# Attention's output projection as three split products, and the router reordered

### Which function is being tuned?

```python
def mla_attention(x, k_nope, k_rope, v, w_q_a, q_norm_g, w_q_b, w_o, cos, sin):
    ...
    o = jnp.moveaxis(o, 0, 1).reshape(bsz, s, MLA_N_HEADS * MLA_V)
    return o @ w_o

def moe_swiglu(x, w_router, b_router, w_gate, w_up, w_down):
    logits = (x @ w_router).astype(jnp.float32) + b_router
    top_val, top_idx = lax.top_k(logits, TOP_K)
    top_w = jax.nn.softmax(top_val, axis=-1)
    gates = jnp.einsum("bsk,bske->bse", top_w,
                       jax.nn.one_hot(top_idx, N_EXPERTS, dtype=jnp.float32))
    out = jnp.zeros_like(x)
    for e in range(N_EXPERTS):
        out = out + gates[..., e:e + 1].astype(x.dtype) * swiglu(x, w_gate[e], w_up[e], w_down[e])
    return out

        mix = mla_attention(h, k_nope, k_rope, v, mla_w_q_a[bi], mla_q_norm_g[bi],
                            mla_w_q_b[bi], mla_w_o[bi], cos, sin)
        h = layer_norm(DN_ALPHA * h + mix, ln_g[layer, 0], ln_b[layer, 0])
        ...
        h = layer_norm(DN_ALPHA * h + ffn, ln_g[layer, 1], ln_b[layer, 1])
```

### What was edited?

The eight units of the output projection go through the split places (each needs ACT and DVE once), the attention output is written as a high and a low part, and each float32 product becomes three products of parts. Four of the eight units are split during the attention, four after it. The projection's order of heads and tiles is new, and tile 0's transposes stand ahead of the last head of tile 1. The router multiplies with the tokens as the stationary operand, 16 and 8 columns wide, tile by tile, which leaves out the transposed logits. The choice, the gather and the first expert's rows are reordered, the residual times ALPHA is written by ACT instead of DVE, and the end forms the scatter matrix from the row numbers, sends the last item's rows out in halves and takes the norm's statistics by halves.

```diff
-S_MOE = S_KVQ + KD
+S_O = S_KVQ + KD
+S_MOE = S_O + AH
...
-        wrt_hi, wrt_lo = sb("wrt_hi", [P, KD, NE], F32R), sb("wrt_lo", [P, KD, NE], F32R)
+        wrt = sb("wrt", [P, KD, 2 * NE], F32R)
+        wrt_hi, wrt_lo = wrt[:, :, 0:NE], wrt[:, :, NE:2 * NE]
...
-            return direct_used, n - R_O + 1
+            return lo_done, n - R_O + S_O - S_Z + 1
...
-            for h, t in tile_by_tile(0, AH):
+            def mixer_rows(h, t):
+
                 if t == 0:
-                    pe.wait_ge(*full(R_O + h))
+                    split_in(S_O + h)
                 for f in range(2):
-                    last = mm(ps[:, 4 + 2 * t + f, :], o_T[:, h, tok(t)], unit(R_O + h)[:, f * 512:(f + 1) * 512],
-                              start=(h == 0), stop=(h == AH - 1))
+                    last = three(ps[:, 4 + 2 * t + f, :], (h_hi[:, h, tok(t)], h_lo[:, h, tok(t)]),
+                                 part(S_O + h, f * 512, (f + 1) * 512), h == 0, h == AH - 1)
                 if t == NT - 1:
-                    last.then_inc(direct_used, 1)
+                    last.then_inc(parts_used, 1)
                 elif h == AH - 1:
                     last.then_inc(tile0_mm, 1)
-            idle_products(3, 9)
-            for t in range(NT):
-                to_channel_major(t, 2)
-
-            turned(4, NE, (wrt_hi, wrt_lo), hT_done, 6 * NT - 1, 4).then_inc(rt_mmT, 1)
-            pe.wait_ge(rt_T_ready, 1)
-            turn_back(4, NE, logits_T).then_inc(rt_mm, 1)
-
-            idle_products(6, 5)
+
+            def router(t):
+
+                for k in range(KD):
+                    if k % 4 == 0:
+                        pe.wait_ge(hT_done, 2 * (2 * NT + t) + k // 4 + 1)
+                    mm(ps[:, 4 + t, 0:2 * NE], h_hi[:, k, tok(t)], wrt[:, k, :], start=(k == 0), stop=False)
+                    last = mm(ps[:, 4 + t, 0:NE], h_lo[:, k, tok(t)], wrt_hi[:, k, :], start=False, stop=(k == KD - 1))
+                last.then_inc(rt_mm, 1)
+
+            for h in range(2):
+                mixer_rows(h, 0)
+                mixer_rows(h, 1)
+            for h in range(2, AH):
+                mixer_rows(h, 0)
+            for h in range(2, 7):
+                mixer_rows(h, 1)
+            to_channel_major(0, 2)
+            mixer_rows(7, 1)
+            idle_products(3, 3)
+            router(0)
+            idle_products(3, 6)
+            to_channel_major(1, 2)
+            router(1)
+            idle_products(6, 3)
             pe.wait_ge(chosen_done, 1)
-            mm(ps[:, 5, 0:NE], stri[:], chosen[:, 0, :], start=True, stop=True)
-            group(ps[:, 5, NE:2 * NE], [(stri[:], chosen[:, 1, :]), (ones[:], chosen[:, 0, :])])
-            mm(ps[:, 5, 2 * NE:3 * NE], ones[:], chosen_sum[:], start=True, stop=True).then_inc(pos_mm, 1)
+            mm(ps[:, 5, 2 * NE:4 * NE], stri[:], chosen[:].rearrange("p t e -> p (t e)"), start=True, stop=True)
+            mm(ps[:, 5, 4 * NE:6 * NE], ones[:], chosen[:].rearrange("p t e -> p (t e)"), start=True, stop=True)\
+                .then_inc(pos_mm, 1)
 
...
                                  [(h_tok[:, t, k * P:(k + 1) * P], pick[:, t, :]) for t in range(NT)])
+                    if k == 3:
+                        last.then_inc(gat_half, 1)
                 last.then_inc(m_gat, 1)
...
+            pe.wait_ge(gates_done, 1)
             slot_rows(0)
...
-                down_moe(NC - 1)
-
-            pe.wait_ge(last_pick, NT)
-            for t in range(NT):
-                last = tr(ps[:, 4, t * P:(t + 1) * P], pick[:, t, :], ident[:])
-            last.then_inc(last_tr, 1)
+                pe.wait_ge(m_hT, i * NC + NC)
+                for f in range(2):
+                    for j in range(DN):
+                        r = AT["dn", NC - 1, j]
+                        split_moe(r)
+                        last = three(ps[:, f, :], (hid_hi[:, (NC - 1) % 2, j, :], hid_lo[:, (NC - 1) % 2, j, :]),
+                                     part(S_MOE + r, f * 512, (f + 1) * 512), False, j == DN - 1)
+                        if f == 1:
+                            last.then_inc(parts_used, 1)
+                    if f == 0:
+                        last.then_inc(y_half, 1)
+
             pe.wait_ge(last_scat, 1)
-            pe.wait_ge(m_yec, n_items + 1)
-            for t in range(NT):
-                for f in range(2):
+            for f in range(2):
+                pe.wait_ge(y_last, f + 1)
+                for t in range(NT):
                     mm(ps[:, 2 * t + f, :], scat[:, t, :], y_e[:, f * 512:(f + 1) * 512], start=True, stop=True)\
                         .then_inc(m_sc, 1)
...
+                if h in (1, 3):
+                    high(R_O + h // 2, S_O + h // 2)
...
-                A(o_T[:, h, t * P:(t + 1) * P], ps[:, 4 + a % 2, 0:P], ACT.Copy).then_inc(o_done, 1)
+                A(h_hi[:, h, t * P:(t + 1) * P], ps[:, 4 + a % 2, 0:P], ACT.Copy).then_inc(o_high, 1)
...
+                if a in (9, 12):
+                    high(R_O + a // 3 - 1, S_O + a // 3 - 1)
             out_T(AH * NT - 2)
             out_T(AH * NT - 1)
-            for r in range(EARLY):
+            for h in range(4, AH):
+                high(R_O + h, S_O + h)
+            for r in range(2):
                 high(R_MOE + r, S_MOE + r)
+            h_high(0, 2)
+            high(R_MOE + 2, S_MOE + 2)
+            high(R_MOE + 3, S_MOE + 3)
+            h_high(1, 2)
+            act.wait_ge(ln_done, 2 * 3 * NT)
             for t in range(NT):
-                h_high(t, 2)
+                A(moe_acc[:, t, :], h_tok[:, t, :], ACT.Copy, scale=ALPHA).then_inc(moe_zero, 1)
 
             act.wait_ge(gap_done, 1)
             A(gap_e[:], gap[:], ACT.Exp).then_inc(gap_exp, 1)
 
-            def expert_rows_high(i):
-                act.wait_ge(m_gat, i + 1)
+            def expert_rows_high(i, gathered=None):
                 for b in range(2):
+                    if b == 0 and gathered is not None:
+                        act.wait_ge(gathered, 1)
+                    else:
+                        act.wait_ge(m_gat, i + 1)
                     A(h_hi[:, 4 * b:4 * b + 4, 0:P], ps[:, 2 + b, :].rearrange("p (k c) -> p k c", k=4), ACT.Copy)\
                         .then_inc(m_xehi, 1)
 
             act.wait_ge(route_done, 1)
             n_extra = act.value_load(ctl[0:1, 0:1], min_val=0, max_val=MAX_EXTRA)
             n_items = act.snap(n_extra + NE)
-            expert_rows_high(0)
...
-            act.wait_ge(parts_used, n_items * ITEM + S_MOE)
             act.wait_ge(y_e_free, n_items + 1)
             act.wait_ge(m_rowc, n_items + 1)
-            for f in range(2):
-                last = A(y_e[:, f * 512:(f + 1) * 512], ps[:, f, :], ACT.Copy, scale=row_tab[:, 0, 1:2])
-            last.then_inc(m_yec, 1)
+            act.wait_ge(y_half, n_items)
+            A(y_e[:, 0:512], ps[:, 0, :], ACT.Copy, scale=row_tab[:, 0, 1:2]).then_inc(y_last, 1)
+            act.wait_ge(parts_used, n_items * ITEM + S_MOE)
+            A(y_e[:, 512:D], ps[:, 1, :], ACT.Copy, scale=row_tab[:, 0, 1:2]).then_inc(y_last, 1)
...
+            low(R_O, S_O)
+            low(R_O + 1, S_O + 1)
...
+            def out_low(a):
+                h, t = divmod(a, NT)
+                dve.wait_ge(o_high, a + 1)
+                c = slice(t * P, (t + 1) * P)
+                TT(h_lo[:, h, c], ps[:, 4 + a % 2, 0:P], h_hi[:, h, c].bitcast(F32), ALU.subtract).then_inc(o_done, 1)
+
             masked_max(0)
             masked_max(1)
             for a in range(NA):
                 if a + 2 < NA:
                     masked_max(a + 2)
+                if a >= 3:
+                    out_low(a - 3)
                 nk = (a % NT + 1) * P
                 dve.wait_ge(exp_done, a + 1)
                 step(V.reciprocal(rinv[:, a:a + 1], psum_row[:, a:a + 1]))
                 TS(prob[:, a % 4, 0:nk], prob[:, a % 4, 0:nk], rinv[:, a:a + 1], None, ALU.mult).then_inc(prob_done, 1)
-            for r in range(EARLY):
-                low(R_MOE + r, S_MOE + r)
+                if a in (10, 13):
+                    low(R_O + (a - 1) // 3 - 1, S_O + (a - 1) // 3 - 1)
+            for a in range(NA - 3, NA):
+                out_low(a)
+            for h in range(4, AH):
+                low(R_O + h, S_O + h)
+
+            def route(t):
+
+                dve.wait_ge(rt_mm, t + 1)
+                step(TT(logits[:, t, :], ps[:, 4 + t, 0:NE], b_rt, ALU.add))
+                step(TT(logits[:, t, :], ps[:, 4 + t, NE:2 * NE], logits[:, t, :], ALU.add))
+                step(V.max(top_v[:, t, :], logits[:, t, :]))
+                step(V.max_index(top_i[:, t, :], top_v[:, t, :], logits[:, t, :]))
+                step(V.tensor_copy(top_f[:, t, :], top_i[:, t, 0:2]))
+                for k in range(2):
+                    ins = TS(one_hot[:, k, t, :], slot_iota[:, 0:NE], top_f[:, t, k:k + 1], None, ALU.is_equal)
+                step(ins)
+                return TT(chosen[:, t, :], one_hot[:, 0, t, :], one_hot[:, 1, t, :], ALU.add)
+
```

(131 more changed lines are left out.)

### What does the profiler show before the change?

One profiled execution on the slowest core, in us unless ns is written; L12 is line 12 of the kernel. 1 busy time (PEld: TensorE's weight loads), 2 busy tenths in 40 slices (PEclk: granted clock), 3 DMA queues, 4 the chain that ended last, 5 costly groups with the idle time before them and its releaser, 6 DMA issues.

```text
span 1344.6 us, 19760 instructions
## 1 busy us (share of the span) xinstructions
PE 1293.4 (96%) x6123; PEld 1046.2 (78%) x6123; DVE 1061.3 (79%) x1420; ACT 907.7 (68%) x1268; POOL 65.3 (5%) x97
## 2 busy tenths in 40 slices
PE   7999899999998999899999999999999999999996
PEld 6997777788886864678888888888888888888884
DVE  6986875555556154699999999999999998998998
ACT  6668843444443351478888878888878888888784
POOL 4000101000000000100000000000000000000000
PEclk9999999999999999899999999999999999999999
DMA  9654343565544134599999999999999999999992
GB/s 352 235 175 151 117 177 135 188 219 188 187 148 147 34 141 130 204 375 383 340 397 379 340 406 372 351 404 364 348 408 359 367 388 351 385 380 340 411 384 97
DMA packets 104910, 378.46 MB, mean 281 GB/s; under 512 B 12176, under 2 KB 12432, under 8 KB 104224
## 3 DMA queue, kind: packets, MB, share of 16 engines
q1 hardware_dynamic: 101664, 366.30, 73.5%
q0 software_dynamic: 3200, 11.57, 3.2%
HBM read 369.93 MB, written 7.90 MB: 281 GB/s over the span
## 4 chain that ended last, share of the span: by engine, by line
PE 87%; DVE 6%; ACT 3%; issue 2%; DMA 1%; POOL 1%; POOLq 0%; SPq 0%; DVEq 0%; ACTq 0%
PE ps L562 26%; PE ps L564 26%; PE ps L563 25%; PE ps L549 3%; PE ps L930 2%; PE ps L994 2%; DVE w_lo L1374 1%; ACT w_hi L1053 1%; DMA raw<-w_xbc_dram 1%; ACT work L1112 1%; DVE h_lo L1565 1%; PE ps L962 1%; DVE bn L1539 0%; POOL pow_out_t L479 0%; DVE h_tok L1537 0%
## 5 line engine op out<-in xcount | busy, mean ns | idle before, releaser
L1796 DVE TENSOR_TENSOR w_lo<-raw,w_hi 128x1024 fp32r<-128x1024 f32 x528 | 634.9, 1222 | 61.3 <-ACT w_hi L1304 48.5
L1304 ACT ACTIVATE w_hi<-raw 128x1024 fp32r<-128x1024 f32 x528 | 555.5, 1060 | 101.9 <-PE ps L564 97.8
L562 PE MATMUL ps<-w_hi,h_hi 128*128 128x512 f32 (+1 forms) x976 | 392.0, 402 | 6.9 <-DVE h_lo L1565 4.5
L564 PE MATMUL ps<-w_hi,h_lo 128*128 128x512 f32 (+1 forms) x976 | 381.8, 391 | 0.0
L563 PE MATMUL ps<-w_lo,h_hi 128*128 128x512 f32 (+1 forms) x976 | 379.8, 389 | 0.0
L562 PEld LDWEIGHTS ps<-w_hi,h_hi 128*128 128x128 f32 x976 | 184.2, 189 | 42.8 <-DVE h_lo L1565 3.8
L564 PEld LDWEIGHTS ps<-w_hi,h_lo 128*128 128x128 f32 x976 | 183.8, 188 | 39.9
L563 PEld LDWEIGHTS ps<-w_lo,h_hi 128*128 128x128 f32 x976 | 184.7, 189 | 35.2
L562 PE MATMUL ps<-w_hi,hid_hi 128*128 128x512 f32 x440 | 175.7, 399 | 3.4 <-DVE hid_lo L1590 1.5
L1053 ACT ACTIVATE w_hi<-raw 128x1024 fp32r<-128x1024 f32 (+1 forms) x134 | 137.9, 1041 | 59.2 <-PE ps L564 52.6
L563 PE MATMUL ps<-w_lo,hid_hi 128*128 128x512 f32 x440 | 174.0, 396 | 0.0
(11 more groups left out here) (294 smaller groups left out, 1193.1 us busy)
## 6 DMA issues: line engine op xcount, KB each, us to landing
raw<-w_moe_gu_dram SPq DMA_DIRECT2D x356, 512.0 KB, 5.5
raw<-w_moe_dn_dram SPq DMA_DIRECT2D x176, 512.0 KB, 5.7
raw<-w_ffn_gu_dram SPq DMA_DIRECT2D x44, 512.0 KB, 4.6
raw<-w_xbc_dram SPq DMA_DIRECT2D x24, 512.0 KB, 9.6
raw<-w_ffn_dn_dram SPq DMA_DIRECT2D x22, 512.0 KB, 4.7
raw<-w_z_dram SPq DMA_DIRECT2D x16, 512.0 KB, 3.4
raw<-w_out_dram SPq DMA_DIRECT2D x16, 512.0 KB, 4.7
ln_gb<-ln_gb_dram SPq DMA_DIRECT2D x4, 1024.0 KB, 8.0
```

The costliest lines, as they stand in the source:

```text
L562: mm(outp, a[0], b[0], start=first, stop=False)
L564: return mm(outp, a[1], b[0], start=False, stop=last)
L1304: A(w_hi[:, (S_MOE + r) % NPART, :], unit(R_MOE + r), ACT.Copy).then_inc(hi_done, 1)
L1796: TT(w_lo[:, (S_MOE + r) % NPART, :], unit(R_MOE + r), w_hi[:, (S_MOE + r) % NPART, :].bitcast(F32), ALU.subtract)\
```

### How long did it take before?

| what | value |
|---|---|
| time, median of 3 (lowest to highest) | 1346.64 us (1346.14 to 1347.6) |
| the profiled execution: its own time / its span | 1346.33 us / 1344.6 us |
| PE busy over the span | 1293.4 us (96%) |
| DVE busy / ACT busy | 1061.3 us (79%) / 907.7 us (68%) |
| PE busy from 480 to 506.4 us (attention) | 24.29 of 26.40 us; DVE 13.94, ACT 18.13 |
| PE busy from 506.4 to 534 us (output projection) | 27.60 of 27.60 us |
| PE busy from 534 to 560 us (norms, router, gather) | 20.87 of 26.00 us; granted clock 0.93 |
| PE busy from 575 to 1327 us (the experts' loop) | 751.22 of 752.00 us |
| PE busy from 1327 to 1344.6 us (the end) | 4.53 of 17.60 us |
| a unit's high part on ACT / low part on DVE, mean | 1041 ns / 1198 ns |

### What was expected?

The prediction took PE to bound the experts' loop, with savings in the serial stretches before and after it: -5.6 + 1.5 + 1 - 4 - 1 - 2 = -10.1 us, so 1336.5 us, range 1333 to 1341.

### Faster or slower?

The edit hardly moved the run time (+0.38%).

The changed kernel takes 1352.44 us (median of 6, 1351.34 to 1353.27) against 1346.84 us before (median of 6): 5.6 us more, a ratio of 1.0038 with a 95% interval of 1.0027 to 1.0048. It is slower, by 0.4%, and the forecast was 1336.5 us. The profiled execution took 1353.12 us, with a span of 1351.3 us.

The account below looks back on a forecast made before the run.

Parts of the forecast that it names:

- The splits and low halves inside the attention: In the attention: they take slack of DVE and ACT, with 1 us allowed for what reaches PE.
- The projection: After the attention: 96 split products at 0.23 us take 22.1 us instead of 27.75 us, 5.6 us less.
- the 1.5 us given back: At the projection: about 1.5 us lost to the last output's low half and low parts ahead of the second norm.
- The router: Second norm to logits' copy, 12.9 us: narrow products, tile 0's partly early, no transposed logits, about 4 us less.
- the gather: Before the first expert product: splitting the first half during the gather saves about 1 us.
- The end: Scatter's products to last norm: early scatter matrix and statistics of each half as it lands save about 2 us.
- The loop between: Experts' loop: PE busy for 751.22 of 752.00 us with the same products, so it shifts as a whole.
- The rival that was named: Attention and before norms: eight unit splits, about 2.2 us each, fall between PE's steps, 18 us, giving 1354 us; slower 0.03.

Follow-up runs that it names:

- the five other changed kernels: Low half behind the probabilities, 1347.71 us; two unit splits behind the attention, 1350.49; both moves, 1341.37; projection undone, 1343.15; the same with one wait added, 1351.38.

### Why was the prediction wrong?

The main cause of the 5.6 us more is a ring of waits in the attention that the order of two DVE instructions closed. The changed kernel needs the attention's output as a high part (ACT) and a low part (DVE). A step is one head and one tile of 128 tokens. The change put the low part of step a-3 ahead of the normalising of step a in DVE's queue. That low part waits for ACT's high part, which stands in ACT's queue behind its copy of the transposed probabilities of step a-1; the copy waits for PE's transposes, and these wait for DVE's normalising of step a-1. So each step waited for the one before it through three engines: 3.45 us a pair of steps against 2.48, and the attention took 33.13 us against 22.68. With only the two DVE instructions changed in order, the pairs into which no split of a unit of weights falls were bound by PE again, the attention took 27.05 us and the kernel 1347.71 us. With the wait alone put into a kernel without the split projection, the attention went from 22.69 to 27.25 us and the kernel from 1343.15 to 1351.38 us; of these 8.2 us the stretches of the two profiles show 6.0.

The prediction's steps, one by one:

- "The splits and low halves inside the attention take slack of DVE and ACT; I allow 1 us for what reaches PE." This is the step that failed. It reckoned with idle time: ACT was busy for 15.78 and DVE for 13.84 of the attention's 22.68 us before, and for 17.99 and 20.32 us with the additions, so by busy time they fitted. But slack of an engine is not slack of a chain. The cost was 10.45 us. With the low part put behind the normalising and the two splits put behind the attention it was 0.98 us. Against that kernel, the ring alone costs the attention 7.3 us and the two unit splits inside it alone 3.4 us (the three sum to 11.7 us, so in the changed kernel they overlap by about 1.2). A split is an ACT piece of 1.06 and a DVE piece of 1.23 us in a loop whose steps were 1.24 us apart.
- The projection: 96 products at 0.23 us for 27.75 us, 4.1 us less net. Its stretch came out 1.24 us less: PE had waited in the attention, its granted clock had fallen, and the first 13 products ran 0.43 us apart or more instead of 0.23. With the low part and the two splits moved as above, the clock stayed at 1.00, the stretch took 23.80 us, and the term was 4.0 us: the net size was right for a PE at its full clock. In part that is luck, as the new order also puts tile 0's eight transposes into this stretch (0.79 us with both moves), which before stood behind the second norm; the 1.5 us given back were not meant for them, and the next stretch is rid of them.
- The router, 4 us less, and the gather, 1 us less: the stretch gave 3.0 us, and 3.9 us with those two moves. From the second norm to the gather's start it was 19.04 us before, 17.14 after and 15.59 with both moves, so the router's term was too large. From the gather's start to the first expert product it was 5.91 us before and 4.80 after, as forecast, but by luck: in the five other changed kernels, with the same instructions, it is 5.47 to 5.49 us, 0.4 less. ACT does not split the first half during the gather, as the forecast had it: its queue first reads the number of extra work items, the last result of DVE's choice (L1818, lines below), and in all six changed kernels its split starts 0.97 or 0.98 us after that cast starts. So DVE's chain now sets the start of the experts; in the changed kernel PE's gather merely started later.
- What lengthens that chain is read from the traces and was not tried by itself. On DVE the choice for tile 0 (551.75 to 553.5 us) stands ahead of the second tile's low half, which starts at 553.54 though ACT's high parts begin at 551.92. And six products whose results nobody reads hold PE from 556.57 us on, 2.91 us or 0.49 each, where in the kernel before 18 of them took 4.05 us, 0.23 each: the choice is ready at 558.40 us and the first product that needs it starts at 559.27, 0.87 us later (0.49 with both moves). PE's granted clock in that stretch is 0.84 against 0.92 with both moves.
- The end: 2 us less; it was 1.6 us.
- The loop between keeps its length: 767.88 and 768.03 us. This held.
- The rival that was named, eight splits of 2.2 us each between PE's steps, 18 us in all, had the right place and for the most part the wrong cause: two splits inside the attention cost 3.4 us of it, and the wait, which had no price in it, cost twice that.

These are the lines for the router and the gather in the changed kernel's timeline (start us, us, engine, line, operation):

```profile
558.23 0.17 DVE L1757 TENSOR_TENSOR chosen<-one_hot 128x8 f32<-128x8 f32 x1
...
559.27 0.45 PE L963 MATMUL ps<-chosen,stri 128*128 128x16 f32 x2
...
564.91 0.17 DVE L1818 CAST ctl<-ctl_f 128x4 int32<-128x4 f32 x1
...
565.88 1.09 ACT L1332 ACTIVATE h_hi<-ps 128x512 fp32r<-128x512 f32 x2 [7.18 <-DVE ctl L1818]
```

The Trainium skill, page "TensorE: Matmul & The Clock Gate", section "Wait — 56ns, not 53.3ns?", gives 426.7 ns from start to start for 512 columns at 1.2 GHz and 215.7 ns at 2.4 GHz. The half-rate products here, 0.43 us apart, agree with the first. At the full clock the split products stand 0.23 us apart, more than the second figure, and the measurement is what counts here.

With the low part behind the normalising and the two splits behind the attention the kernel takes 1341.37 us (ratio to before 0.9951, 0.9933 to 0.9970). So the change had its gain in it, and the place of one instruction and of two splits in a queue turned it into a loss.

### What carries over to other kernels?

When work is added to an engine inside a loop over several engines, look at what the new instruction waits for and what stands behind it in the same queue: an instruction that waits for a late result, put ahead of one that feeds an early stage, joins two steps that had overlapped. Busy shares can't show this; the chain of waits can, since a step that goes round three engines reads as a ring there. Time in which PE only waits is paid again in the next stretch, if its clock falls, as in the projection here (26.53 us against 23.80). And products that only fill a wait stand in PE's queue too: here six of them held back the product behind them by 0.87 us.

### What was not expected of the hardware?

In the changed kernel's attention PE was idle for 8.7 of 33.13 us, 7.4 of them ahead of the transposes and none of these waits over 1.45 us, and its granted clock fell to half for a time (mean 0.88 in that stretch): a group of score products took 1.06 us at 508.57 us where one of the same shape had taken 0.59 us at 503.72, and the projection ran at 0.43 us a product up to 524.6 us. With only the low part moved behind the normalising PE was idle for 5.3 of 27.05 us, and still the projection began at half rate. Against the changed kernel, that move alone gave 4.7 us, moving the two splits alone 2.0 us, and both together 11.1 us. Of these four kernels only the one with both moves kept the clock at 1.00 through the attention and the projection, with PE idle for 2.8 of 23.66 us in the attention. The two stretches from the projection's first product to the first expert product took 48.5 us in the changed kernel and with either move alone, and 44.9 us with both.
